# Second layer norm of a decoder layer: three of eight centerings on GpSimd instead of VectorE

## The edit

GpSimd subtracts the mean from chunks 2, 5 and 7 of every large tile of the second norm. ScalarE copies the mean with negative sign from PSUM to SBUF (`lmn`), after its square of the mean, and GpSimd adds that copy to the chunk in place. Each centering stands in GpSimd's queue between the running sums of the next tile: 2 after the sum of chunk 2, 5 after that of chunk 4, 7 after that of chunk 5; for the last tile all three follow at the end. On VectorE the step ("c", k) of these chunks becomes a wait for GpSimd at the same place in the order.

```diff
+        lmn = Ub32[:, 5120:5632]
...
+        PC = (2, 5, 7)
...
+            def neg_mean(p):
+                n = ORDER2[p][1]
+                act.wait_ge(LN[1]["p_mean"], p + 1)
+                if p >= 2:
+                    act.wait_ge(l_ct, 3 * (p - 1))
+                A(lmn[:, 0:n], pb[6][:, 0:n], AF.Copy, scale=-(2.0 ** -10)).then_inc(a_mn, 1)
...
                 A(lvar[:, 0:n], pb[6][:, 0:n], AF.Square, scale=2.0 ** -10).then_inc(L["a_rstd"], 1)
+                if L is LN[1] and p >= 1:
+                    neg_mean(p)
...
+                if what == "c" and L is LN[1] and kk in PC:
+                    dve.wait_ge(l_ct, 3 * (p - 1) + PC.index(kk) + 1)
+                    return
                 if what == "c":
+                    if L is LN[1] and kk == 0:
+                        dve.wait_ge(a_mn, p)
                     stt(X, pb[6][:, 0:n], -(2.0 ** -10), X).then_inc(L["v_ln"], 1)
...
-            for p in range(1, 5):
-                ln_sum(LN[1], p, ORDER2, range(1, 8))
-            ln_sum(LN[1], 5, ORDER2, range(1, 7))
+            def center(p, kk):
+                t0, n = ORDER2[p]
+                if kk == PC[0]:
+                    pool.wait_ge(a_mn, p)
+                pool.tensor_tensor(out=X1(kk, t0, n), in0=X1(kk, t0, n), in1=lmn[:, 0:n], op=ALU.add).then_inc(l_ct, 1)
+
+            for p in range(1, 6):
+                ln_sum(LN[1], p, ORDER2, (1, 2))
+                if p >= 2:
+                    center(p - 1, PC[0])
+                ln_sum(LN[1], p, ORDER2, (3, 4))
+                if p >= 2:
+                    center(p - 1, PC[1])
+                ln_sum(LN[1], p, ORDER2, (5,))
+                if p >= 2:
+                    center(p - 1, PC[2])
+                ln_sum(LN[1], p, ORDER2, (6, 7) if p < 5 else (6,))
+            for kk in PC:
+                center(5, kk)
```

More of the change, by code:

```diff
@@ L177, in build_program @@
         LN = [dict((n, sem(f"{n}{j}")) for n in ("v_x", "a_lsq", "p_mean", "p_msq", "v_stat", "a_rstd", "v_ln", "l_sum", "a_ln", "v_sum", "v_sv") if j == 0 or n not in ("v_x", "v_sv")) for j in range(2)]
+        l_ct, a_mn = sem("l_ct"), sem("a_mn")
         mm_up, a_rl, v_h, mm_dn, v_res = sem("mm_up"), sem("a_rl"), sem("v_h"), sem("mm_dn"), sem("v_res")
@@ L287, in build_program @@
         sum0 = lambda order, p: sum(0 if n == NS else 7 for _, n in order[:p])
-        ln0 = lambda order, p: sum(4 if n == NS else 16 for _, n in order[:p])
+        PC = (2, 5, 7)
         big_before = lambda order, p: max([i + 1 for i in range(p) if order[i][1] != NS], default=0)
         NORM = [("c", 0), ("c", 1), ("c", 2), ("s", 0), ("c", 3), ("s", 1), ("c", 4), ("s", 2), ("c", 5), ("s", 3), ("c", 6), ("s", 4), ("c", 7), ("s", 5), ("s", 6), ("s", 7)]
+        NORM2 = [x for x in NORM if not (x[0] == "c" and x[1] in PC)]
+        ln0 = lambda order, p: sum(4 if n == NS else 16 if order is ORDER1 else 13 for _, n in order[:p])
+        vn = lambda L, order, p, step: ln0(order, p) + (NORM if L is LN[0] else NORM2).index(step) + 1
         NORM_D = {1: NORM[0:1], 2: NORM[1:4], 3: NORM[4:6], 4: NORM[6:9], 5: NORM[9:12], 6: NORM[12:15], 7: NORM[15:16]}
@@ L930, in ln1_out @@
                 xn = lt1[kk % 4][:, 0:n]
-                act.wait_ge(LN[0]["v_ln"], ln0(ORDER1, p) + NORM.index(("s", kk)) + 1)
+                act.wait_ge(LN[0]["v_ln"], vn(LN[0], ORDER1, p, ("s", kk)))
                 A(X1(kk, t0, n), xn, AF.Identity, scale=vecs[:, V_L1G + kk:V_L1G + kk + 1], bias=vecs[:, V_L1B + kk:V_L1B + kk + 1]).then_inc(LN[0]["a_ln"], 1)
@@ L967, in ln2_out @@
                 t0, n = ORDER2[p]
-                act.wait_ge(LN[1]["v_ln"], ln0(ORDER2, p) + NORM.index(("s", kk)) + 1)
+                act.wait_ge(LN[1]["v_ln"], vn(LN[1], ORDER2, p, ("s", kk)))
                 A(X1(kk, t0, n), lt1[kk % 4][:, 0:n], AF.Identity, scale=vecs[:, V_L2G + kk:V_L2G + kk + 1],
@@ L1302, in ln_norm @@
                 X = X1(kk, t0, n)
+                if what == "c" and L is LN[1] and kk in PC:
+                    dve.wait_ge(l_ct, 3 * (p - 1) + PC.index(kk) + 1)
+                    return
                 if what == "c":
+                    if L is LN[1] and kk == 0:
+                        dve.wait_ge(a_mn, p)
                     stt(X, pb[6][:, 0:n], -(2.0 ** -10), X).then_inc(L["v_ln"], 1)
                 else:
-                    dve.wait_ge(L["v_ln"], ln0(order, p) + NORM.index(("c", kk)) + 1)
+                    if L is LN[0] or kk not in PC:
+                        dve.wait_ge(L["v_ln"], vn(L, order, p, ("c", kk)))
                     if kk == 0:
```

## The program it belongs to

```python
def layer_norm(x, g, b):
    xf = x.astype(jnp.float32)
    mu = jnp.mean(xf, axis=-1, keepdims=True)
    var = jnp.mean(jnp.square(xf - mu), axis=-1, keepdims=True)
    y = (xf - mu) * lax.rsqrt(var + LN_EPS) * g.astype(jnp.float32) + b.astype(jnp.float32)
    return y.astype(x.dtype)

def decoder_layer(...):
    ...
    x = layer_norm(ALPHA * x + (1 + g1) * m, ln1_g, ln1_b)
    v = x * (1 + scale2) + shift2
    hid = relu(v @ w_up) ** 2
    x = layer_norm(ALPHA * x + (1 + g2) * (hid @ w_down), ln2_g, ln2_b)
```

## Baseline

| what | value |
|---|---|
| time, median of 3 runs | 1249.24 us (1243.72 to 1249.6) |
| profiled execution: its time / span of its slowest core | 1243.22 us / 1241.7 us |
| PE busy | 1075.6 us (87%) |
| VectorE (DVE) busy | 753.8 us (61%) |
| ScalarE (ACT) busy | 561.7 us (45%) |
| GpSimd (POOL) busy | 329.3 us (27%) |
| mean matmuls of the five large tiles of the second norm, in the trace | 1155.23, 1174.52, 1194.74 (one of its two records), 1212.74, 1225.55 us |

### Its profile

The page is one execution under the profiler, slowest core; times in us unless marked ns, Lnnn a source line. Parts: engine busy times, 40 slices in busy tenths (PEclk is TensorE's granted clock), DMA queues, the critical chain, the costliest instruction groups (busy, mean ns, idle before and its releaser), DMA issues.

```text
span 1241.7 us, 21182 instructions; the slowest of 8 cores (1231.7 to 1241.7 us)
## 1 busy us (share of the span) xinstructions
PE 1075.6 (87%) x6984; PEld 538.5 (43%) x7097; DVE 753.8 (61%) x1053; ACT 561.7 (45%) x944; POOL 329.3 (27%) x358
## 2 busy tenths in 40 slices
PE   0079987887999998989699999999999999999964
PEld 0035434333555554545344444444444444444443
DVE  1089976667888888888425557444344444434685
ACT  0077783664666666666326566201300330033565
POOL 1122113334556556545222230000000000001431
PEclk9999997987999999999799999999999999999986
DMA  9991033997556764422730040422222222221123
GB/s 233 235 189 26 1 87 105 260 300 162 90 92 102 111 112 78 77 55 50 244 134 1 1 85 1 69 36 50 35 35 35 35 44 42 34 35 20 51 85 136
DMA packets 32697, 110.91 MB, mean 89 GB/s; under 512 B 4112, under 2 KB 6800, under 8 KB 31104
## 3 DMA queue, kind: packets, MB, share of 16 engines
q0 software_dynamic: 17952, 48.18, 24.8%
q1 hardware_dynamic: 12336, 52.99, 13.3%
q10 hardware_dynamic: 2304, 8.39, 2.0%
HBM read 128.88 MB, written 28.83 MB: 127 GB/s over the span
## 4 chain that ended last, share of the span: by engine, by line
PE 55%; DVE 18%; DMA 10%; issue 9%; ACT 7%; POOL 1%; DVEq 0%; ACTq 0%; SPq 0%; POOLq 0%
PE PS L42 53%; DVE s_R L996 11%; ACT s_R L656 6%; DVE s_R L988 5%; DMA s_WR<-w_ada 5%; DMA nss<-s_R 3%; DMA s_R<-sts 1%; DMA s_U<-woutb 1%; PE PS L547 1%; DVE s_U L993 1%; DVE s_U L988 1%; PE PS L457 1%; POOL s_R L1470 0%; ACT s_small L656 0%; ACT s_U L656 0%
## 5 line engine op out<-in xcount | busy, mean ns | idle before, releaser
L42 PE MATMUL PS<-s_R,s_WR 128*128 128x512 bf16 (+2 forms) x2967 | 529.2, 334 | 6.8 <-DVE s_R L988 1.7
L42 PEld LDWEIGHTS PS<-s_R,s_WR 128*128 128x128 bf16 x3024 | 253.6, 98 | 279.0 <-issue 5.8
L42 PE MATMUL PS<-s_U,s_WR 128*128 128x512 bf16 (+1 forms) x1413 | 276.6, 342 | 24.6 <-ACT s_R L656 10.7
L656 ACT ACTIVATE s_U<-PS 128x512 f32<-128x512 f32 (+1 forms) x171 | 83.6, 509 | 307.7 <-PE PS L42 303.3
L996 DVE SCALAR_TENSOR_TENSOR s_R<-PS,s_mod,s_R 128x512 f32<-128x512 f32 (+1 forms) x168 | 121.3, 724 | 145.3 <-PE PS L42 144.3
L656 ACT ACTIVATE s_R<-PS 128x1024 f32<-128x1024 f32 (+4 forms) x207 | 151.5, 756 | 87.6 <-PE PS L423 33.9
L42 PEld LDWEIGHTS PS<-s_U,s_WR 128*128 128x128 bf16 x1440 | 118.6, 98 | 146.3 <-issue 33.1
L988 DVE TENSOR_TENSOR s_R<-PS,s_U 128x512 bf16<-128x512 f32 (+1 forms) x160 | 91.5, 586 | 126.5 <-ACT s_U L656 126.1
L996 DVE SCALAR_TENSOR_TENSOR s_R<-s_R,s_vecs 128x1024 f32<-128x1024 f32 (+1 forms) x96 | 129.2, 1346 | 41.4 <-ACT s_R L656 37.0
L1501 POOL TENSOR_TENSOR s_R<-s_R 128x512 bf16<-128x512 f32 x64 | 101.8, 1593 | 126.1 <-DVE s_R L1215 75.0
L988 DVE TENSOR_TENSOR s_R<-PS,s_R 128x512 f32<-128x512 f32 (+1 forms) x150 | 107.4, 758 | 22.3 <-PE PS L42 15.3
(11 more groups left out here) (162 smaller groups left out, 882.1 us busy)
## 6 DMA issues: line engine op xcount, KB each, us to landing
s_R<-x SPq DMA_DIRECT2D x8, 2048.0 KB, 19.5
s_WR<-w_in POOLq DMA_DIRECT2D x36, 256.0 KB, 10.6
s_R<-sts SPq DMA_DIRECT2D x16, 512.0 KB, 7.8
zscr<-s_R ACTq DMA_DIRECT2D x16, 512.0 KB, 8.0
nss<-s_R SPq DMA_DIRECT2D x16, 512.0 KB, 8.6
s_WR<-w_ada POOLq DMA_DIRECT2D x32, 256.0 KB, 7.6
s_R<-zscr SPq DMA_DIRECT2D x16, 512.0 KB, 4.1
s_WR<-w_up POOLq DMA_DIRECT2D x16, 512.0 KB, 5.2
```

Of the source, the lines that this page charges most:

```text
L42: last = pe.matmul(out, lhsT=l, rhs=m, start=(i == 0), stop=(i == len(pairs) - 1))
L656: A = lambda out, in_, func=AF.Copy, **kw: act.activation(out=out, in_=in_, func=func, **kw)
```

## Expected

VectorE was taken to bound the kernel where the change acts. Terms 2 x 1.4 + 0.4 + 1.3 - 0.2 = 4.3 us longer, on 1249.24 us before, gave 1253 us, 8 times in 10 between 1246 and 1258.

## Timing with the edit

New time over old: 1.0074, so slower.

| | before | changed |
|---|---|---|
| time, median of 7 runs | 1249.24 us (1243.72 to 1258.79) | 1258.97 us (1255.66 to 1260.14) |
| profiled execution: time / span of its slowest core | 1243.22 / 1241.7 us | 1260.14 / 1258.6 us |
| VectorE (DVE) busy | 753.8 us | 743.3 us |
| GpSimd (POOL) busy | 329.3 us | 343.9 us |

The ratio is 1.0074, with a 95% interval of 1.0049 to 1.0098: slower, by little. A later repeat gave 1248.1 against 1241.97 us, ratio 1.0046 (1.0030 to 1.0063); it is among the experiments. Medians and ratios leave out one execution of the kernel before (1294.98 us) and one of a kernel of the experiments (1388.38 us), in which four cores ran at a lower clock than the rest and much longer.

The account below looks back on a forecast made before the run.

Parts of the forecast that it names:

- VectorE bounds these stages: Second norm: VectorE runs without a gap; the change takes 1.8 us off each 512-wide tile, 1.0 off each 256-wide one.
- ScalarE's copy of the negative mean is off the path: Second norm: the negative mean costs ScalarE about 0.6 us, inside a gap of 0.96 us.
- VectorE stalls behind GpSimd: Where centerings stood, VectorE waits for GpSimd's 1.27 us adds; residual 7 and the mean come about 1.4 us late.
- the forecast short third stall: Full 512-wide stage, third wait for GpSimd: short, with the removed centering giving something back; 1.4 us late after it.
- The last tile gains 0.2 us: Last tile, no sums beside it: eight ScalarE outputs of 4.89 us set the end; gain 0.2 us.
- The outcome named for the other side: GpSimd centers before VectorE's wait; 1.8 us per tile comes off, about 1243 us; faster by over 0.5%: 0.07.

## Afterwards

### Why the prediction failed

The main cause of the slower time is the place of the centerings in GpSimd's queue. The one of chunk 2 stood behind the running sum of chunk 2, the one of chunk 5 behind that of chunk 4. Each of these sums starts only after a residual (VectorE's addition of a product to the stream), and VectorE, which goes on in its own order, soon waited for the centering: 1.69 us and 1.03 us in one 512-wide stage, against 1.8 us of work taken off it. With the same centerings moved one or two sums ahead, and nothing else, both waits disappeared, the second norm took 91.5 to 92.1 us in place of 107.1 (100.6 in the kernel before), and the kernel 1239.16 us where the one before took 1249.5.

The prediction said 1253 us (1246 to 1258), most likely within 0.5% of the time before. Measured were 1258.97 us, 0.74% slower (interval 0.49 to 0.98%); in a repeat 0.46% slower (0.30 to 0.63%). I count the second norm in five stages, from one mean matmul (PE's sum that gives the mean) to the next, and a tail to the end; stages 2 to 5 norm one tile each while the next comes in, stages 2 to 4 one of 512 tokens. The squares are the eight matmuls on PE that sum the squares right behind the mean. Point by point:

- VectorE bounds these stages: right. With the three centerings left out on both engines, the 512-wide stages shortened from 19.3 and 19.4 to 17.5 and 17.6 us, the 1.8 us of three removed steps each.
- ScalarE's copy of the negative mean is off the path: right. With the copy alone and all centerings back on VectorE, the second norm took 100.2 to 100.7 us against 100.6.
- VectorE stalls behind GpSimd: right in kind. The sum for the four stages 2 to 5 was 1.4 + 1.4 + 0.4 + 1.3 = 4.5 us; measured, from VectorE's first step of a stage to the next mean matmul, were 1.1 + 1.5 + 0.35 + 1.4 = 4.4 us. The residual of chunk 3 in the first of them was forecast 1.3 us late and came 1.2 us late (4.23 us after that first step, 3.06 before). That the sum fits so closely is partly luck: the forecast short third stall didn't occur, and 0.4 us of stage 3 are a longer wait that was not forecast and that no run explains. GpSimd had been idle for 3.42 us, with the copied mean in SBUF for the last 1.2 of them, and did not center until the sum ahead of it had been done. The Trainium skill, page "PSUM — Partial Sum Buffer", section "Engine vs sequencer instructions", says the queues of ScalarE, VectorE and GpSimd are strict first in, first out; the trace agrees with its 3.42 us of idling.
- The last tile gains 0.2 us: mis-sized; it gained 0.5, since its eight ScalarE outputs took 4.39 us in place of 4.89.
- The failed step is a term left out: what PE's longer gap does to its clock. The prediction delayed the mean by VectorE's stalls alone and let PE's sums behind it cost what they had cost. But the stall made PE idle 3.84 us in place of 2.73 ahead of stage 3, and the granted clock over the squares there was 0.52 in place of 1.00: 3.57 in place of 1.89 us, 1.7 us on the path. Ahead of stage 4 PE idled 5.96 in place of 4.44 us, and the squares took 3.62 in place of 2.81 us; with a slightly slower mean matmul, 0.95 us. Together 2.6 us. That PE's idle time is the cause was shown by filling it: with two repeated products and a gap of 0.40 us ahead of stage 3 the squares took 1.89 us and the stage 20.9 us on all eight cores, 22.57 without, though VectorE's waits were still there. Ahead of stage 4, with a gap of 1.6 us, they took 1.89 us too. With one repeated product and a gap of 2.12 us ahead of stage 3 they still took 3.57 us, so how long a gap does it stays open.
- 4.4 + 2.6 - 0.5 = 6.5 us is the measured difference of the second norm. The first measurement showed 9.7 us between medians, and the left-out term does not carry it out of the range by itself: with 2.6 us more, and 0.5 for the last tile in place of 0.2, the forecast would have been some 1256 us. The other 3 us, which put it 1 us above the range, lie ahead of the second norm as far as the profiled executions show: of the 16.9 us between their spans 10.4 do. Each run of the changed kernel was ended there by a core with a granted clock of 0.944 to 0.948 over the whole span, in the profiled one low already in the first 600 us; in the repeat, with all cores at 0.963 or more, the difference was 6.1 us. For the kernel before, that measurement kept the clocks of one execution only, so how the 3 us came about between the two kernels is not shown.
- The outcome named for the other side, GpSimd ahead of VectorE and 1243 us, was possible, but not with this order of the queue: with the centerings moved ahead the kernel took 1239.16 us.

GpSimd's add of two 128x512 operands took 1.27 us where VectorE's centering took 0.68, 1.9 times as long. The Trainium skill, page "GPSIMD Engine Reference", section "Engine selection", puts two-input element-wise work there at about twice VectorE's time; the trace agrees. It also says, in "Key points", that the two engines contend when VectorE reads two inputs from SBUF. VectorE's steps here read one from PSUM, and they took 0.68 and 0.74 us beside a centering of GpSimd as well as without one, so nothing in these stages tests that rule.

### What to carry to other kernels

Before moving a step to another engine, write down for each moved step when its input is ready, when its consumer reaches it, and what stands ahead of it in the new queue; here the same 15 adds cost 6.5 us in one order and gained 8.9 us one or two places earlier in the queue. Compare the removed work with the waits that replace it in the first engine's own order, not with the new engine's idle share, which was 73% here. And when a stall lengthens a gap of PE just ahead of matmuls on the path, price those matmuls at the lower clock too: 3.57 us for eight that had taken 1.89.

### What the runs showed of the hardware

The length of PE's gap does not settle the clock behind it. Ahead of stage 3 a gap of 2.73 us left the squares at full clock on all eight cores (kernel before); 2.12 us did not (one repeated product). In the changed kernel gaps of 3.83 to 3.85 us did not on seven cores, but 3.83 us did on the eighth, where the granted clock over the squares was 1.00:

```profile
1173.65 1.10 PE L552 MATMUL PS<-s_U,s_cst 128*128 128x512 f32 x2 [3.83 <-POOL s_U L1575]
1174.58 1.89 PE L42 MATMUL PS<-s_U,s_onesb 128*128 128x512 bf16 x8
```

And 2.48 us gave 1.04 us once and 1.92 us once for the same eight 256-wide matmuls. Gaps of 0.40 us (two repeated products) and 0.94 us (centerings early) went with full clock in stage 3 on every core, as the 2.73 us did. What else decides was not found.

In stage 3 of the changed kernel VectorE's first wait was 2.04 us where stage 2 had 1.69, though GpSimd's centering took the same time; this is the last 0.4 us of that stage. The slower squares are not its cause, as the wait was 2.04 us again in the run with two repeated products, where they ran at full clock. Its cause stays open.
